# Retention's small products set between the rows of the gate projection

### Which function is being tuned?

```python
def retention(q, k, v, g, proj_w):          # 4 heads, keys of 128, values of 256
    ...
    def step(state, xs):
        qb, kb, vb = xs
        scores = jnp.einsum("bhid,bhjd->bhij", qb, kb) * decay_mask
        inner = jnp.einsum("bhij,bhjv->bhiv", scores, vb)
        cross = jnp.einsum("bhid,bhdv->bhiv", qb, state) * xi[None, :, :, None]
        state = state * gamma_c[None, :, None, None] + jnp.einsum(
            "bhjd,bhjv->bhdv", kb * zeta[None, :, :, None], vb)
        return state, inner + cross
    ...
    o = o * lax.rsqrt(jnp.mean(o * o, axis=-1, keepdims=True) + EPS)
    o = o.reshape(B, L, V_W) * jax.nn.silu(g.astype(jnp.float32))
    return o.astype(out_dtype) @ proj_w
...
    conv_out = conv_module(a, b, conv_dw_w[l], conv_dw_b[l], conv_ln_g[l], conv_ln_b[l], conv_proj_w[l])
    ret_out = retention(q, k, v, g, ret_proj_w[l])
    merged = jax.nn.sigmoid(gate_c) * conv_out + jax.nn.sigmoid(gate_r) * ret_out
    h = h + merged @ w_out[l]
    h = h + peer(rmsnorm(h, norm_ffn_g[l]), peer_w_q[l], peer_sub_keys[l], peer_u[l], peer_v[l])
```

### What does the change do?

The scores and outputs of the heads stand between the gate projections on TensorE, in the order inner(0), turns 0 and 1, gr 0, inner(1), outer(0), states 0 and 1, turns 2 and 3, gc 0, inner(2), outer(1), states 2 and 3, inner(3), gc 1, outer(2), outer(3), mean, gr 1. ScalarE takes their squares in the same order. The keys by token (`k_tok`) lie in the second half of TMP and no longer in the place of the score products `p_a`, and three waits follow from that. The order of VectorE's work is as before.

```diff
@@ first_units
-    for h in range(HEADS + 1):
-        if h < HEADS:
-            units += [("sc", h, j, "dve") for j in range(NA + 1)]
-        if h > 0:
-            units += [("pv", h - 1, i, "dve") for i in FIRST]
-    units += [("kz", 0, 0, "act"), ("kz", 1, 0, "act")]
-    units += [("gr", 0, t, "act") for t in FIRST]
...
+    units += inner(0) + [("kz", 0, 0, "act"), ("kz", 1, 0, "act")] + gates("gr", 0)
+    units += inner(1) + outer(0) + [("st", 0, 0, "act"), ("st", 1, 0, "act"), ("kz", 2, 0, "act"), ("kz", 3, 0, "act")] + gates("gc", 0)
+    units += inner(2) + outer(1) + [("st", 2, 0, "act"), ("st", 3, 0, "act")] + inner(3) + gates("gc", 1)
+    units += outer(2) + outer(3) + [("mean", 0, 0, "dve")] + gates("gr", 1) + [("var", 0, 0, "act")]
@@ block_kernel
-        k_tok = at_word(p0, 2 * (NA + 1) * P).rearrange("p (b j d) -> p b j d", b=2, j=NA + 1)
+        k_tok = view("TMP", 2 * N, 2 * (NA + 1) * P).rearrange("p (b j d) -> p b j d", b=2, j=NA + 1)
@@ load_chunk (the slot of the first retention weight)
-                    wait_unit(sp, "st", HEADS - 1, 0)
+                    wait_unit(sp, "pv", HEADS - 1, NA - 1)
@@ TensorE
+            def inner_products(h):
+
+                wait_emptied(pe, "k", h)
+                for j, (a, rows) in enumerate(key_tiles):
+                    first = 0 if j == 0 else (j - 1) * P
+                    bank = open_bank("sc", h, j)
+                    nc.tensor.matmul(bank[0:rows, 0:TA - first], k_a[:, h, a:a + rows], q_a[:, h, first:TA], start=True, stop=True).then_inc(unit_done, 1)
+
+            def outer_products(h):
+
+                pe.wait_ge(p_ready, (NA + 1) * (h + 1))
+                for i in FIRST:
+                    bank = open_bank("pv", h, i)
...
+                    product(bank[:, 0:DV], pairs).then_inc(unit_done, 1)
...
+            inner_products(0)
             turn_keys(0)
             turn_keys(1)
             project("gr", 0, 8, FIRST)
+            inner_products(1)
+            outer_products(0)
             add_state(0)
             add_state(1)
             turn_keys(2)
             turn_keys(3)
             project("gc", 0, 9, FIRST)
+            inner_products(2)
+            outer_products(1)
             add_state(2)
             add_state(3)
+            inner_products(3)
             project("gc", 1, 10, FIRST)
+            outer_products(2)
+            outer_products(3)
             pe.wait_ge(conv_done, CT)
@@ ScalarE
-            for h in range(HEADS):
+            def square_outputs(h):
                 for i in FIRST:
...
+            for h in range(2):
+
+                wait_emptied(act, "g", 1, NA - 1)
+                turned_keys(h)
             high_part(19)
-            for t in FIRST:
-                empty("gr", 0, t, gate_c(t)[:, 0:N], None, ACT.Sigmoid)
+            keep_gates("gr", 0)
             high_part(20)
+            square_outputs(0)
             keep_state(0)
             keep_state(1)
             turned_keys(2)
             turned_keys(3)
             high_part(21)
-            for t in FIRST:
-                empty("gc", 0, t, gate_b(t)[:, 0:N], None, ACT.Sigmoid)
+            keep_gates("gc", 0)
             high_part(22)
+            square_outputs(1)
             keep_state(2)
             keep_state(3)
+            high_part(23)
+            keep_gates("gc", 1)
+            square_outputs(2)
+            square_outputs(3)
...
@@ GpSimd
-            wait_emptied(pool, "g", 1, NA - 1)
+            wait_unit(pool, "st", HEADS - 1, 0)
             nc.gpsimd.iota(small["iota"], pattern=[[1, TOP]], base=0, channel_multiplier=0, allow_small_or_imprecise_dtypes=True).then_inc(iota_set, 1)
```

More of the change, by code:

```diff
@@ L80, in first_units, with inner, outer, gates @@
     units += [("g", n, t, "dve") for n in range(2) for t in FIRST]
-    for h in range(HEADS + 1):
-        if h < HEADS:
-            units += [("sc", h, j, "dve") for j in range(NA + 1)]
-        if h > 0:
-            units += [("pv", h - 1, i, "dve") for i in FIRST]
-    units += [("kz", 0, 0, "act"), ("kz", 1, 0, "act")]
-    units += [("gr", 0, t, "act") for t in FIRST]
[L88 to L94, removed]
+    def inner(h):
+        return [("sc", h, j, "dve") for j in range(NA + 1)]
+    def outer(h):
+        return [("pv", h, i, "dve") for i in FIRST]
+    def gates(stage, n):
+        return [(stage, n, t, "act") for t in FIRST]
+    units += inner(0) + [("kz", 0, 0, "act"), ("kz", 1, 0, "act")] + gates("gr", 0)
+    units += inner(1) + outer(0) + [("st", 0, 0, "act"), ("st", 1, 0, "act"), ("kz", 2, 0, "act"), ("kz", 3, 0, "act")] + gates("gc", 0)
+    units += inner(2) + outer(1) + [("st", 2, 0, "act"), ("st", 3, 0, "act")] + inner(3) + gates("gc", 1)
+    units += outer(2) + outer(3) + [("mean", 0, 0, "dve")] + gates("gr", 1) + [("var", 0, 0, "act")]
     units += [("oT", t, i, "act") for t in FIRST for i in range(2)]
@@ L711, in _ @@
             wait_emptied(pe, "v", 1, NA)
[L712 to L730, removed]
+            def inner_products(h):
[8 more added lines that the diff above has]
+                    bank = open_bank("pv", h, i)
+                    pairs = [(p_a[0:META, h % 2, i * P:(i + 1) * P], v_meta[0:META, h * DV:(h + 1) * DV])]
+                    for j in range(i + 1):
+                        a = p_at[j + 1] + (i - j) * P
+                        pairs.append((p_a[:, h % 2, a:a + P], v_a[:, j, h * DV:(h + 1) * DV]))
+                    product(bank[:, 0:DV], pairs).then_inc(unit_done, 1)
             def turn_keys(h):
@@ L1122, in keep_state, with keep_gates @@
                 empty("st", h, 0, state[:, h, :], lambda bank: bank[:, 0:DV])
-            turned_keys(0)
-            turned_keys(1)
+            def keep_gates(stage, n):
+                for t in FIRST:
+                    to = gate_c(t) if stage == "gr" else gate_b(t)
+                    empty(stage, n, t, to[:, n * N:(n + 1) * N], None, ACT.Sigmoid)
+            for h in range(2):
+                wait_emptied(act, "g", 1, NA - 1)
+                turned_keys(h)
             high_part(19)
-            for t in FIRST:
-                empty("gr", 0, t, gate_c(t)[:, 0:N], None, ACT.Sigmoid)
+            keep_gates("gr", 0)
             high_part(20)
+            square_outputs(0)
             keep_state(0)
@@ L1155, in gate_channels @@
                     A(squares[:, c, :], cv[:, c, :], ACT.Sigmoid, scale=lg[:, c:c + 1], bias=lb[:, c:c + 1]).then_inc(conv_sig, 1)
-            high_part(23)
-            for t in FIRST:
-                empty("gc", 1, t, gate_b(t)[:, N:D], None, ACT.Sigmoid)
             square_channels(0)
-            for t in FIRST:
-                empty("gr", 1, t, gate_c(t)[:, N:D], None, ACT.Sigmoid)
+            keep_gates("gr", 1)
             root_channels("var")
```

### What does the profiler show before the change?

One profiled execution on the slowest core, in us unless ns is written; L12 is line 12 of the kernel. 1 busy time (PEld: TensorE's weight loads), 2 busy tenths in 40 slices (PEclk: granted clock), 3 DMA queues, 4 the chain that ended last, 5 costly groups with the idle time before them and its releaser, 6 DMA issues.

```text
span 1795.4 us, 16398 instructions
## 1 busy us (share of the span) xinstructions
PE 1101.7 (61%) x4884; PEld 570.6 (32%) x4884; DVE 1225.0 (68%) x2941; ACT 358.2 (20%) x999; POOL 1161.6 (65%) x1053
## 2 busy tenths in 40 slices
PE   7998997986677666868555454555433333343344
PEld 6976745854423222323213122322100000000001
DVE  3864117766998998858667676777777777777552
ACT  5543302211112232121122111211100112001001
POOL 5672203476777776767757776677777777777774
PEclk9998998998888878889786777776656666666556
DMA  7441615999999999999989999999999999999998
GB/s 283 158 171 47 257 53 201 389 354 410 393 410 408 402 387 367 413 352 402 411 331 404 389 409 411 409 409 408 409 399 408 399 401 410 410 403 402 403 409 313
DMA packets 159449, 637.56 MB, mean 355 GB/s; under 512 B 18288, under 2 KB 19184, under 8 KB 153472
## 3 DMA queue, kind: packets, MB, share of 16 engines
q0 software_dynamic: 147456, 536.94, 76.0%
q1 hardware_dynamic: 11904, 99.57, 13.9%
HBM read 634.34 MB, written 2.10 MB: 354 GB/s over the span
## 4 chain that ended last, share of the span: by engine, by line
DMA 29%; PE 25%; POOL 18%; DVE 15%; issue 9%; ACT 2%; SPq 1%; DVEq 0%; POOLq 0%; ACTq 0%
DMA arena<-in_peer_u,arena 16%; DMA arena<-in_peer_v,arena 12%; PE bank L610 9%; POOL arena L1815 9%; POOL arena L1805 9%; DVE arena L1696 7%; PE bank L940 6%; PE bank L669 6%; PE token_rows L610 3%; DVE arena L1425 1%; DMA w_whole<-in_w_halves 1%; ACT arena L1284 1%; PE bank L619 0%; DVE token_rows L1425 0%; POOL arena L1824 0%
## 5 line engine op out<-in xcount | busy, mean ns | idle before, releaser
L940 PE MATMUL bank<-arena 128*32 128x512 f32 x1984 | 382.9, 912 | 637.2 <-DMA arena<-in_peer_v,arena 588.9
L1805 POOL DMA_INDIRECT arena<-in_peer_u,arena x512 | 525.0, 1025 | 254.8 <-issue 132.7
L1815 POOL DMA_INDIRECT arena<-in_peer_v,arena x496 | 511.0, 1030 | 270.8 <-PE bank L940 136.1
L1696 DVE CUSTOM_DVE_ANT_0 arena<-arena,token_rows 128x1024 bf16<-128x1024 f32 x256 | 312.6, 1221 | 169.8 <-DMA arena<-in_peer_u,arena 165.3
L1696 DVE CUSTOM_DVE_ANT_0 arena<-arena 128x1024 bf16<-128x1024 f32 x256 | 314.4, 1228 | 137.0 <-DMA arena<-in_peer_u,arena 130.5
L610 PE MATMUL bank<-arena 128*128 128x256 f32 (+3 forms) x1118 | 336.7, 458 | 12.4 <-DVE arena L1545 5.6
L940 PEld LDWEIGHTS bank<-arena 128*32 128x32 f32 x1984 | 75.5, 143 | 838.6 <-issue 775.4
L610 PEld LDWEIGHTS bank<-arena 128*128 128x128 f32 (+1 forms) x1118 | 209.8, 203 | 152.6 <-issue 132.9
L1787 POOL TENSOR_TENSOR w_low<-w_whole,w_high 128x2048 fp32r<-128x2048 f32 x24 | 110.3, 4605 | 86.5 <-ACT w_high L1041 86.5
L610 PE MATMUL token_rows<-arena 128*128 128x512 f32 (+1 forms) x426 | 150.8, 509 | 0.0
L1264 ACT ACTIVATE arena<-arena 128x16 f32<-128x16 f32 x32 | 6.9, 216 | 624.8 <-DVEq L1713 624.8
(11 more groups left out here) (195 smaller groups left out, 1100.2 us busy)
## 6 DMA issues: line engine op xcount, KB each, us to landing
arena<-in_w_in SPq DMA_DIRECT2D x12, 2048.0 KB, 11.0
w_whole<-in_w_in SPq DMA_DIRECT2D x8, 2048.0 KB, 7.7
arena<-in_peer_wq SPq DMA_DIRECT2D x8, 2048.0 KB, 10.7
arena<-in_ret_proj SPq DMA_DIRECT2D x4, 2048.0 KB, 10.2
arena<-in_w_out SPq DMA_DIRECT2D x4, 2048.0 KB, 12.3
arena<-in_peer_u,arena POOLq DMA_INDIRECT x512, 9.2
arena<-in_peer_v,arena POOLq DMA_INDIRECT x512, 9.0
w_whole<-in_w_halves SPq DMA_DIRECT2D x3, 2048.0 KB, 12.6
```

The source lines that it names most:

```text
L940: last = nc.tensor.matmul(y[n][32 * c:32 * c + 32, :], lhs_w[:, k, :], v_ring[:, k % SLOTS, n * N:(n + 1) * N], start=False, stop=False)
L1696: nc.vector.tensor_tensor_reduce(out=junk, in0=u_ring[:, k % SLOTS, :], in1=rows, scale=1.0, scalar=0.0, op0=ALU.mult, op1=ALU.add, accum_ ...
L1805: nc.gpsimd.indirect_dma_start(u_ring[:, k % SLOTS, :], None, peer_u, bass.IndirectOffsetOnAxis(experts[:, at:at + 1], 0)).then_inc(u_in[k ...
L1815: nc.gpsimd.indirect_dma_start(v_ring[:, k % SLOTS, :], None, peer_v, bass.IndirectOffsetOnAxis(turned_e[:, at:at + 1], 0)).then_inc(v_in[ ...
```

### How long did it take before?

| | |
|---|---|
| time, median of 3 runs | 1798.43 us (1795.4 to 1800.33) |
| time of the profiled execution | 1797.16 us |
| its span | 1795.4 us |
| PE busy | 1101.7 us (61%) |
| DVE busy | 1225.0 us (68%) |
| ACT busy | 358.2 us (20%) |
| POOL busy | 1161.6 us (65%) |
| DMA | 637.56 MB, mean 355 GB/s |

### What was predicted before the run?

TensorE was taken to set the pace, starved by VectorE's taps: 29.77 us becomes 17.5, 12.3 less, minus about 1.3 for new waits; 1798.4 - 11 = 1787.4, rounded to 1787.5 us, 8 times in 10 between 1783 and 1794.

### Did it help?

Faster: a run takes 0.76% less time than it did.

| | before | after |
|---|---|---|
| time, median of 5 runs | 1798.43 us (1795.4 to 1804.91) | 1786.68 us (1783.8 to 1788.26) |
| ratio to before | | 0.9924, 95% interval 0.9899 to 0.9949 |
| span of the profiled execution | 1795.4 us | 1782.0 us |

The account below looks back on a forecast made before the run.

Parts of the forecast that it names:

- TensorE sets the pace, and it is starved: In retention's scores and outputs, TensorE bounds the time but waits for VectorE's convolution taps; busy 2.98 and 1.78 of 5 us.
- The sum: Scores, outputs and two key turns: 17.5 us in place of 29.77, 12.3 less; about 1.3 off for waits leaves 11.
- The new cost of the small products: On TensorE between projections at full clock: outputs 11.2 us, scores about 5.6, key turns 0.7, together 17.5 us.
- The new waits: TensorE's key turn and next gate tile wait for a bank of head 0's outputs, about 1.3 us.
- strongest way to a slower kernel: ScalarE and VectorE hold banks and weight parts; TensorE waits some 4 us at four joints, 16 against 12.3, ending at 1802.
- The last tap: VectorE's last convolution taps should end some 10 us ahead of the mean.
- four more table loads on ScalarE: ScalarE loads more tables between Sqrt and Sigmoid, off the path; no number of loads given.
- the stage of gathers: The later stage, paced by gathers, should pass on the 11 us, but could swallow the gain.

### Why was the prediction right, and which step of it was not?

**The time and the main cause.** Forecast were 1787.5 us (1783 to 1794), measured 1786.68 us, 11.75 us less than before. The cause is VectorE's work between the heads of retention. Before, it ran scores, eight convolution taps and outputs of each head in a row, 29 us with no pause over 0.22 us, and TensorE followed it, with 18.0 us of work at full clock in a stretch of 29.77 us, from the end of the last projection of `g` to the first gate projection. Now three gate projections of 11.1 to 11.4 us on TensorE lie between the heads, VectorE's work falls under them, and TensorE has one hole of 0.09 us in 71.92 us; the same work took 83.64 before. With the taps alone moved behind the last head, and TensorE's old order kept, the stretch was 18.37 us and the kernel took 1788.56 us beside 1800.2, a ratio of 0.9900 (0.9866 to 0.9934) where the change has 0.9924 (0.9899 to 0.9949). So this alone gives what the change gives, within what these runs can tell, and shows the cause. Moving the keys by token to their new place alone gave a ratio of 0.9997 (0.9970 to 1.0023): it goes with the order and gives nothing itself.

**The step that failed: what bounds the stretch.** The prediction began with "TensorE sets the pace, and it is starved". It was starved, as the prediction said, by VectorE's taps, but then VectorE set the pace. With 17 filler matmuls in TensorE's idle time its clock stayed at 1.00 where it had been 0.50, and the stretch was 29.78 us, 0.01 us from before. The sum wasn't hurt, since it compared whole stretches. At the low clock the small products took 4.7 us longer than with the fillers (5.50 us for 2.98, 2.51 for 1.44, 2.53 for 1.46), and none of that was in the stretch. The products of a head also waited for the PSUM bank of an earlier output more than for their own operands: the longest wait, 3.52 us, ended with the scaling that freed such a bank.

**The new cost of the small products: 17.5 us forecast, 17.96 measured** (71.92 us, less the 53.87 of the gate projections, states and other key turns that followed in the kernel before, less the hole of 0.09). The forecast priced 40 output instructions at 0.281 us, the mean of the states' instructions, 11.2 us in all. They took 5.88 us for 20, so 11.8. The scores took 5.56 us for 5.6 forecast, two key turns 0.65.

**The new waits: 1.3 us forecast, 0.09 measured.** The prediction took 1.3 us off because TensorE's key turn needs the PSUM bank of a head 0 output, which VectorE frees only after its score products and eight taps. In the kernel after VectorE freed it at 147.43 us and TensorE came for it at about 148.4, so there was no wait. That the joint is real, and how near, was shown by eight more multiply-adds a head on VectorE, which took 24.4 us in all: TensorE then waited 4.82 us at this joint and 3.50 at the one of head 1, and the kernel took 1800.33 us beside 1800.2 of before (ratio 0.9988, 0.9968 to 1.0008), so nearly the whole gain was gone. Some 1.5 of the 4.82 us came from one multiply-add that ran as long as a GpSimd instruction beside it, 4.71 us. The prediction's strongest way to a slower kernel was TensorE waiting 4 us at each of four such joints for banks and weight parts. The bank waits of it are this mechanism; the kernel has about 1 us to spare at two joints.

**Clock and waits belong together.** With those eight more multiply-adds a head the waits were 8.5 us and the loss in the stage 12.8: TensorE's clock fell in each long wait, and the gate projection that followed the first took 13.36 us for 11.15. There the low clock was on the path, since TensorE's work was. The Trainium skill, "TensorE: Matmul & The Clock Gate", section "What's actually happening", has the clock at half or full by how busy TensorE has been. The 0.50 behind idle time and the 1.00 with fillers agree; the long spell at 0.50 with TensorE busy, told at the end, doesn't follow from it alone.

**The rest came through.** The last tap ended at 173.9 us, 12 us ahead of the mean over the channels on TensorE (forecast: some 10), and four more table loads on ScalarE, 5.1 us, stayed off the path, as forecast. The first gather came 10.6 us earlier; the stage of gathers neither swallowed the gain nor added to it beyond its own spread (first to last gather from the first table 1466.7 us before, 1463.8 after, 1459.9 to 1471.8 over the other six profiles).

**What stays open.** In the kernel before this stretch has two forms. Profiled twice, it took 29.77 and 34.07 us, and with only the keys by token moved 34.06 and 29.77. In the long form the low clock lasts into the last two heads' outputs (20 instructions in 10.98 us for 5.95), where TensorE sets the pace, and slows the gate projection behind them too (12.20 us for 11.36). In the profile of the kernel after there is no idle time that would lead to it, so beside such executions the gain should be about 5 us more, an estimate from 34.07 less 29.77 and 12.20 less 11.36. What decides between the forms, and how often each occurs, wasn't measured. That the filler matmuls left a median 2.2 us lower (0.9950 to 1.0000) fits with some, and doesn't prove it.

### What carries over to other kernels?

When TensorE idles among small products, look whether the engine that empties their banks is busy without a pause, and with what: work that isn't needed there can wait behind them, or large products can be set between them; here either gave the same. Before pricing TensorE's low clock as a loss, ask whether TensorE or another engine sets that stretch. After such a reordering, count the time to spare at each joint by PSUM banks: here it was 1 us at two of them, and eight more multiply-adds a head on VectorE took back nearly all of the gain.

### What did the runs show of the hardware?

- How long TensorE stayed at the low level of its clock under the same small products differed. In the first profile of before the granted clock fell to 0.50 at about 133.3 us, behind 1.71 us of idle time, and was back at 1.00 at about 147.0, in the midst of the small products, with TensorE busy without a pause from 139.22 us on. In the second it fell at about 140.8 us and stayed at 0.50 to about 164.7, though TensorE was busy without a pause from 142.27 us on; it came back in the gate projection that began at 162.50. Behind the waits of 4.82 and 3.50 us in the kernel with more work on VectorE it was back at 1.00 within some 6 us, in the gate projections.
- Nearly the same idle times led to different low stretches in different executions. After idle 1.71 us the scores took 2.51 us (low) in the first profile of before and 1.44 us (full) in the second, where the clock fell only in the idle 4.59 us that followed. The Trainium skill, "TensorE: Matmul & The Clock Gate", section "What's actually happening", calls the number of slow matmuls at a kernel's start variable from run to run; these profiles show the like in the middle of a kernel.
- A VectorE multiply-add of 128x256 that reads both inputs from SBUF took 4.71 us beside a GpSimd subtraction of 4.80 us, and another 4.70 beside one of 4.68, where most others like it took 0.49. The taps, which take one input from PSUM (`token_rows`), showed nothing of the kind: eight of them took 4.16 us beside a GpSimd subtraction. That the inputs' place makes the difference wasn't tested by itself.
